# A two-block float32 transformer kernel: attention score products moved between the chunks of the weight units, and GpSimd's residue subtraction in two instructions

## The chip, the cores and the metric

One core of one Trainium2 chip runs the whole program. The metric is the device time in microseconds (us); lower is better. TensorE's clock has two levels here, 2.4 GHz and 1.2 GHz; the profile gives the granted clock of a stretch as a share of the full one, so 0.50 is 1.2 GHz.

## The reference

A first block (banded attention, a feed-forward part, a linear recurrence, a second feed-forward part) is not touched. The second block has two layers over 512 tokens of width 1024. The part of each layer that the change touches, cut down:

```python
h = rms_norm_2(x, mix_norm_g[layer])
proj = h @ w_in[layer]                       # 1024 x 2720
da_q, da_k, da_v, sb_q, sb_k, sb_v, c_q, c_kv, k_r = jnp.split(proj, pts, axis=-1)
# differential attention, 4 heads, two maps m of 64 columns each
q = rms_norm_2(q, q_g); k = rms_norm_2(k, k_g)
p = softmax(where(mask, q @ k.T * 64**-0.5 + bias, -inf))     # p[:, :, m]
a = p[:, :, 0] - lam * p[:, :, 1]
y_a = rms_norm_2(a @ v, subln_g) * (1.0 - lam_init)
y_b = stick_breaking(sb_q, sb_k, sb_v, out_g)                 # 4 heads of 64
y_c = latent_attention(c_q, c_kv, k_r, ...)                   # 4 heads of 96
x = x + concat([y_a, y_b, y_c]) @ w_out[layer]
```

Memory attention and a feed-forward part of width 4096 follow in each layer.

## The kernel before

Every large product is done in **units**: 128 output columns of a weight matrix, 1024 rows deep, 512 KB. SyncE loads a unit into one of four slots; ScalarE rounds it to a high part (`w_hi`, line 1236, in `split`), GpSimd subtracts to get the residue (`w_lo`, line 625), and TensorE does eight chunks (`k`) of three matmuls of 512 columns (`three`, lines 664, 665, 670 and, for the last chunk, 667). VectorE then takes the result from its PSUM bank. ScalarE splits a unit two ahead, in `output`, before it waits for the current one.

The queues of the engines are written out by hand, so the order of the text is the order of the work, and engines meet only at semaphores. In the second block, `layer(i)` is written once for each engine and runs in a loop of two.

In the differential attention stage, each head has three units (queries, keys, values). Their results are scaled (`scaled`, line 2212), squared on ScalarE, and summed over features by a float32 matmul with a block of ones (`head_sum`, line 938); ScalarE makes the reciprocal root (`head_rstd`, lines 1529 and 1531), VectorE multiplies (`head_norm`, line 2197), and both split the result into `qh, ql, kh, kl`. Then TensorE does eight score products (four row tiles of widths 128 to 512, two maps) into four half buffers `wide`. VectorE adds the bias and takes the maximum (lines 2263, 2265), ScalarE the exponential (1605), VectorE the weights (2269 to 2277). TensorE turns the weights (lines 691 and 693), ScalarE and VectorE split them (`turned_a`, 1569 and 2228), and TensorE multiplies by the values (`weigh_values`); VectorE copies that out (`take_output`, 2234), and it is normed.

Before the change these score products stand in a row after the three units of their head. The turning and weighing of head h stand between the units of head h+1, and after the last head they stand alone. The stick-breaking stage follows (3 units, then `sb_heads`, which takes four units as arguments and does them beside its scores), then the latent stage (`mla_sums`, `mla_lo`, `mla_hi`).

## Time and profile before

| | us |
|---|---|
| median of 3 runs | 3552.71 |
| lowest and highest | 3547.65, 3557.38 |
| profiled execution, its own time | 3550.04 |
| its span | 3548.2 |
| TensorE busy (share of the span) | 3166.5 (89%) |
| VectorE, ScalarE, GpSimd busy | 1626.1, 1455.8, 759.2 |
| mean granted clock | 0.927 |

The span is from the first to the last instruction. The first block ends near 1790 us; layer 0 of the second block runs from there to about 2667 us and layer 1 from there to the end.

### The profile page before, as it was taken

How to read it: one execution, taken by the hardware profiler on the slowest of the kernel's cores; microseconds unless marked ns; L12 is line 12 of the kernel's file. 1: busy time of each engine (PE TensorE's matmuls, PEld its weight loads, DVE VectorE, ACT ScalarE, POOL GpSimd, SP SyncE). 2: the span in 40 equal slices, each digit the busy share in tenths (PEclk: the TensorE clock that was granted, in tenths of full speed). 3: DMA queues.
4: the chain of work that ended last, by engine and by line, in shares of the span. 5: the costliest groups of instructions: out<-in, count | busy, mean ns of one | idle time of the engine just before them, and what ended most of it. 6: DMA issues, size and time to landing. Idle time of an engine off the chain costs nothing.

```text
span 3548.2 us, 43654 instructions
## 1 busy us (share of the span) xinstructions
PE 3166.5 (89%) x13571; PEld 2479.1 (70%) x13571; DVE 1626.1 (46%) x2425; ACT 1455.8 (41%) x2128; POOL 759.2 (21%) x320
## 2 busy tenths in 40 slices
PE   7999999799997757999968978699998897879998
PEld 5788887588885545888746756488876664658887
DVE  4544544666565437565556344421125535351113
ACT  3333333433344545343344555432334455442323
POOL 1233232000002310000021212144432111214442
PEclk8999999899998878999978989799998898979999
DMA  8322222233331212333221211133332111213332
GB/s 201 96 86 78 66 86 60 76 96 96 94 90 42 74 45 83 93 93 95 65 78 36 55 48 42 30 95 93 92 88 85 48 53 33 60 29 93 94 94 77
DMA packets 486165, 269.41 MB, mean 76 GB/s; under 512 B 9418, under 2 KB 477458, under 8 KB 485620
## 3 DMA queue, kind: packets, MB, share of 16 engines
q1 hardware_dynamic: 479236, 255.85, 25.6%
q10 hardware_dynamic: 6768, 11.62, 1.0%
q8 instruction: 77, 1.26, 0.2%
q14 instruction: 84, 0.69, 0.1%
HBM read 264.12 MB, written 12.21 MB: 78 GB/s over the span
## 4 chain that ended last, share of the span: by engine, by line
issue 54%; PE 29%; POOL 11%; DVE 3%; ACT 2%; DMA 0%; SPq 0%; POOLq 0%; ACTq 0%; DVEq 0%
POOL s_w_lo L625 11%; PE acc L664 8%; PE acc L665 8%; PE acc L670 7%; PE acc L667 1%; PE wide L691 1%; PE misc L938 1%; PE misc L665 0%; PE misc L664 0%; PE misc L670 0%; PE wide L664 0%; DMA s_raw<-attn_w_qkv 0%; SPq L520 0%; DVE s_sc L2022 0%; POOLq L102 0%
## 5 line engine op out<-in xcount | busy, mean ns | idle before, releaser
L625 POOL TENSOR_TENSOR s_w_lo<-s_raw,s_w_hi 128x1024 fp32r<-128x1024 f32 x316 | 759.0, 2402 | 2760.3 <-ACT s_w_hi L1236 2755.2
L664 PE MATMUL acc<-s_h_hi,s_w_hi 128*128 128x512 f32 (+1 forms) x2128 | 873.5, 410 | 119.5 <-POOL s_w_lo L625 44.4
L665 PE MATMUL acc<-s_h_lo,s_w_hi 128*128 128x512 f32 (+1 forms) x2128 | 847.0, 398 | 0.0
L670 PE MATMUL acc<-s_h_hi,s_w_lo 128*128 128x512 f32 (+1 forms) x1862 | 741.3, 398 | 0.0
L664 PEld LDWEIGHTS acc<-s_h_hi,s_w_hi 128*128 128x128 f32 x2128 | 409.1, 192 | 238.2 <-issue 73.0
L1236 ACT ACTIVATE s_w_hi<-s_raw 128x1024 fp32r<-128x1024 f32 x388 | 411.7, 1061 | 387.1 <-DVE s_x L2527 210.9
L665 PEld LDWEIGHTS acc<-s_h_lo,s_w_hi 128*128 128x128 f32 x2128 | 410.5, 193 | 94.9 <-issue 7.1
L670 PEld LDWEIGHTS acc<-s_h_hi,s_w_lo 128*128 128x128 f32 x1862 | 358.6, 193 | 83.9
L664 PE MATMUL acc<-s_hid_hi,s_w_hi 128*128 128x512 f32 x752 | 297.4, 395 | 0.0
L665 PE MATMUL acc<-s_hid_lo,s_w_hi 128*128 128x512 f32 x752 | 297.3, 395 | 0.0
L670 PE MATMUL acc<-s_hid_hi,s_w_lo 128*128 128x512 f32 x658 | 260.0, 395 | 0.0
L664 PE MATMUL acc<-s_h_hi,s_w_hi_f 128*128 128x512 f32 x432 | 177.2, 410 | 20.9 <-DVE s_h_lo L1875 11.1
L665 PE MATMUL acc<-s_h_lo,s_w_hi_f 128*128 128x512 f32 x432 | 173.5, 402 | 0.0
L2517 DVE SCALAR_TENSOR_TENSOR s_u<-acc,s_rstd 128x512 f32<-128x512 f32 x64 | 44.3, 692 | 267.2 <-PE acc L667 257.9
L664 PEld LDWEIGHTS acc<-s_hid_hi,s_w_hi 128*128 128x128 f32 x752 | 141.5, 188 | 33.8
L665 PEld LDWEIGHTS acc<-s_hid_lo,s_w_hi 128*128 128x128 f32 x752 | 141.5, 188 | 33.7
L670 PE MATMUL acc<-s_h_hi,s_w_lo_f 128*128 128x512 f32 x378 | 151.8, 402 | 0.0
L2100 DVE SCALAR_TENSOR_TENSOR s_cv<-s_up,s_cols,s_cv 128x512 f32<-128x512 f32 x192 | 144.1, 750 | 6.1
L1416 ACT ACTIVATE s_cv<-s_up,s_cols 128x512 f32<-128x512 f32 x96 | 78.6, 818 | 163.8 <-DVE s_up L2090 160.2
L670 PEld LDWEIGHTS acc<-s_hid_hi,s_w_lo 128*128 128x128 f32 x658 | 123.8, 188 | 29.6
L2527 DVE TENSOR_TENSOR s_x<-s_x,acc 128x512 f32<-128x512 f32 x48 | 33.0, 688 | 222.1 <-PE acc L667 222.1
L1816 ACT ACTIVATE s_hd<-s_u 128x512 f32<-128x512 f32 x64 | 40.5, 633 | 190.3 <-DVE s_u L2517 189.8
(395 smaller groups left out, 4875.3 us busy)
## 6 DMA issues: line engine op xcount, KB each, us to landing
s_raw<-w_ff SPq DMA_DIRECT2D x128, 512.0 KB, 4.0
s_raw<-ffn_w_up SPq DMA_DIRECT2D x96, 512.0 KB, 3.9
s_raw<-attn_w_qkv SPq DMA_DIRECT2D x72, 512.0 KB, 3.6
s_raw<-ffn_w_down SPq DMA_DIRECT2D x48, 512.0 KB, 3.9
s_raw<-w_in SPq DMA_DIRECT2D x44, 512.0 KB, 4.0
s_raw<-lru_w_in SPq DMA_DIRECT2D x16, 512.0 KB, 3.9
s_raw<-w_out SPq DMA_DIRECT2D x16, 512.0 KB, 4.0
s_raw<-attn_w_o SPq DMA_DIRECT2D x8, 512.0 KB, 4.1
```

The lines of the kernel that those rows point to most:

```text
L625: pool.tensor_tensor(w_lo_of[w][:], raw_b[s][:], w_hi_of[w][:].bitcast(F32), ALU.subtract).then_inc(sems["unit_ready"], 1)
L664: mm(out, ahi, bhi, start=start, stop=False, **kw)
L665: mm(out, ahi, blo, start=False, stop=False, **kw)
L667: mm(out, alo, bhi, start=False, stop=stop, **kw).then_inc(sems[sem], 1)
L670: mm(out, alo, bhi, start=False, stop=stop, **kw)
L691: nc.tensor.transpose(*args)
L938: mm(*args, start=p == 0, stop=True).then_inc(sems["stat_full"], 1)
L1236: fn((w_hi_a if count.ring == "A" else w_hi_b)[w][:], raw_b[s][:], ACT.Copy).then_inc(sems["hi_split"], 1)
L1416: fn(cv[:, s, :], up[:, s, 2:2 + S], ACT.Identity, bias=cols[:, bass.ds(b * KC + v, 1)], scale=cols[:, bass.ds(b * KC + w, 1)]).then_inc(s ...
L1816: fn(hd2[:, n % 2, :], u2[:, n % 2, :], ACT.Square).then_inc(sems["sq32"], 1)
L2100: stt(cv[:, s, :], up[:, s, tap:tap + S], cols[:, bass.ds(b * KC + w, 1)], cv[:, s, :], ALU.mult, ALU.add).then_inc(sems[sem], 1)
L2517: stt(u2[:, n % 2, :], o[:], 0.0, rstd[:], ALU.max, ALU.mult).then_inc(sems["acc_freed"], 1)
```

## The change

The order of TensorE's, ScalarE's and VectorE's work in the attention part of a layer is written anew; nearly the same instructions are issued. Units are done one head ahead: the first three come alone, and from then on the score products, the sums and the turns of head h stand between the chunks of the next three units (`beside_queries`, `beside_keys`, `beside_values`; `k` is the chunk in front of which a piece stands). What is left of the last head stands beside the first common unit. In the stick-breaking stage one unit fewer stands between the two pairs. In the latent stage, the two sums of squares are done first and the second has a bank of its own. In the second block, GpSimd subtracts each unit in two instructions of 512 columns instead of one of 1024.

```diff
+            def unit_by_halves():
+                pool.wait_ge(sems["hi_split"], count("hi_split"))
+                s, h = count.slot(), KC // 2
+                pool.tensor_tensor(w_lo_b[s][:, 0:h, :], raw_b[s][:, 0:h, :], w_hi_b[s][:, 0:h, :].bitcast(F32), ALU.subtract)
+                pool.tensor_tensor(w_lo_b[s][:, h:, :], raw_b[s][:, h:, :], w_hi_b[s][:, h:, :].bitcast(F32),
+                                   ALU.subtract).then_inc(sems["unit_ready"], 1)
...
                 for _ in range(RING_B):
-                    unit(w_hi_b, w_lo_b)
+                    unit_by_halves()
...
+                def last_head(k):
+                    if k == 1:
+                        da_turn(TT - 1)
+                    if k == 4:
+                        weigh_values()
+                def beside_queries(h):
+                    def before(k):
+                        if h > 0:
+                            last_head(k)
+                        if k == 5:
+                            turn_v(1)
+                        if k == 6:
+                            pe.wait_ge(sems["hn_lo"], count("hn_lo", 2))
+                            da_scores(0)
+                            da_scores(1)
+                        if k == 7:
+                            da_scores(2)
+                def beside_keys(h):
+                    def before(k):
+                        if k == 2 and h > 0:
+                            head_sum(ONES, first=1)
+                        if k < 5:
+                            da_scores(3 + k)
+                def beside_values(h):
+                    def before(k):
+                        if k == 1 and h < HEADS_2 - 1:
+                            head_sum(HALVES)
+                        if k == 4 and h < HEADS_2 - 1:
+                            head_sum(HALVES, first=1)
+                        if k > 4:
+                            da_turn(k - 5)
...
                 for h in range(HEADS_2):
...
-                    unit_of(h_hi, h_lo)
-                    head_sum(HALVES)
-                    if h:
-                        turn_a()
-                    unit_of(h_hi, h_lo)
-                    head_sum(HALVES)
-                    if h:
-                        weigh_values()
-                    turn_v()
...
-                turn_a()
-                weigh_values()
-                head_sum(ONES)
+                    next_unit(beside_queries(h))
+                    next_unit(beside_keys(h))
+                    next_unit(beside_values(h))
...
-                sb_heads(next_unit, lambda scores: unit_of(h_hi, h_lo, before=scores), next_unit, next_unit)
+                sb_heads(last_sum_and_unit, next_unit, next_unit, next_unit)
                 next_unit()
                 head_sum(HALVES)
-                next_unit()
                 head_sum(ONES, parts=2)
+                turn_v()
...
                 def mla_sums():
+                    head_sum(ONES, MLA_W, squared="mla_sq")
+                    pe.wait_ge(sems["mla_sq"], count("mla_sq"))
...
+                    mm(bank[count.bank()][0:MLA_W, :], square[0:MLA_W, ONES, 0:MLA_W], sq[0:MLA_W, 1, :], start=True,
+                       stop=True).then_inc(sems["acc_full"], 1)
...
-                    head_sum(ONES, MLA_W, squared="mla_sq")
-                    head_sum(ONES, MLA_W, first=1, squared="mla_sq")
```

VectorE's text of a head in the changed kernel (ScalarE's follows it piece by piece):

```diff
+                for h in range(HEADS_2):
+                    da_scores(h, range(0, 3))
+                    take_unit(0)
+                    da_scores(h, range(3, 8))
+                    take_unit(1)
+                    if h > 0:
+                        da_output(h - 1)
+                    da_weights()
+                    if h < HEADS_2 - 1:
+                        da_queries()
+                        turned_a(0)
+                        head_norm([(tn[:, 1, :], tn[:, 1, :], 0)], "da_k_norm_g_2")
+                        turned_a(1)
+                        head_lo(kl[:], tn[:, 1, :], kh[:])
...
+                    turned_a(2)
+                    values()
+                    last_head()
```

Here is TensorE's queue where the scores of the first head begin, before the change (`s_kh` and `s_qh` are the high parts of keys and queries, `wide0` a score buffer):

```order
L938 MATMUL misc<-s_sq,s_square 128x512
L102 REGISTER_ALU x2
L691 MATMUL misc<-s_square,s_vt2 128x128 x3
L693 MATMUL misc<-s_square,s_vt2 128x128
L102 REGISTER_ALU x2
L664 MATMUL wide0<-s_kh,s_qh 128x128
L665 MATMUL wide0<-s_kl,s_qh 128x128
L667 MATMUL wide0<-s_kh,s_ql 128x128
```

The same place on TensorE in the changed kernel (`acc1` is the bank of the next head's query unit):

```order
L701 MATMUL misc<-s_square,s_vt2 128x128 x3
L703 MATMUL misc<-s_square,s_vt2 128x128
L674 MATMUL acc1<-s_h_hi,s_w_hi3 128x512
L675 MATMUL acc1<-s_h_lo,s_w_hi3 128x512
L680 MATMUL acc1<-s_h_hi,s_w_lo3 128x512
L102 REGISTER_ALU x2
L674 MATMUL wide0<-s_kh,s_qh 128x128
L675 MATMUL wide0<-s_kl,s_qh 128x128
L677 MATMUL wide0<-s_kh,s_ql 128x128
```

A chunk of the next unit now stands between the turned values and the first score product, and more chunks between the later ones.

TensorE's queue where the latent stage's sums begin, before the change (`acc0` gets the rotated queries, `misc` the sums):

```order
L1133 MATMUL misc<-s_tn,s_square 96x512
L102 REGISTER_ALU
L1089 MATMUL acc0<-s_sd,s_square 96x512
L1090 MATMUL acc0<-s_vt2,s_square 96x512
L102 REGISTER_ALU x2
L938 MATMUL misc<-s_sq,s_square 96x512
L102 REGISTER_ALU x2
L938 MATMUL misc<-s_sq,s_square 96x512
```

The same place on TensorE in the changed kernel:

```order
L1190 MATMUL misc<-s_tn,s_square 96x512
L102 REGISTER_ALU x2
L948 MATMUL misc<-s_sq,s_square 96x512
L102 REGISTER_ALU x2
L1141 MATMUL acc0<-s_sq,s_square 96x512
L102 REGISTER_ALU
L1148 MATMUL acc1<-s_sd,s_square 96x512
L1149 MATMUL acc1<-s_vt2,s_square 96x512
```

Both sums have moved ahead of the rotated product, and the second writes its own bank.

## Rows read from the trace of the kernel before

**Rows 1.** Busy time by stretch: differential attention of layer 0, start of latent stage.

```profile
core 0: us, PE busy (x) PEld busy (x) DVE busy (x) ACT busy (x) POOL busy (x), PEclk, DMA share, GB/s
1798.10:1963.80 165.70, 142.92 (x591) 108.44 (x592) 91.17 (x166) 77.39 (x148) 38.89 (x16) 0.84 0.24 68
2071.50:2106.00 34.50, 19.58 (x50) 8.38 (x49) 14.80 (x20) 15.07 (x24) 5.09 (x3) 0.65 0.18 52
```

**Rows 2.** TensorE's waits, 1797 to 1966 us: total us, times, longest.

```profile
PE acc L664 <- POOL s_w_lo L625: 27.7, 1, 27.7
PE wide L664 <- DVE s_kl L2202: 8.2, 4, 2.3
PE wide L664 <- DVE s_sd L2263: 5.2, 3, 2.0
```

**Rows 3.** Timeline of TensorE, layer 0: start us, us, instruction, idle before.

```profile
1836.53 0.40 PE L667 MATMUL acc<-s_h_hi,s_w_lo 128*128 128x512 f32 x1
...
1842.13 0.40 PE L667 MATMUL acc<-s_h_hi,s_w_lo 128*128 128x512 f32 x1
...
1849.90 1.02 PE L938 MATMUL misc<-s_sq,s_square 128*128 128x512 f32 x2
...
1852.63 0.51 PE L691 MATMUL misc<-s_square,s_vt 128*128 128x128 f32 x3
...
1855.02 0.43 PE L664 MATMUL wide<-s_kh,s_qh 64*128 64x128 f32 x2 [1.77 <-DVE s_kl L2202]
...
1888.17 0.58 PE L664 MATMUL wide<-s_kh,s_qh 64*128 64x128 f32 x2 [2.34 <-DVE s_kl L2202]
...
1963.65 0.33 PE L996 MATMUL wide<-s_qh,s_kh 64*128 64x128 f32 x1
```

**Rows 4.** Timeline of VectorE in the second head.

```profile
1866.03 0.20 DVE L2269 RECIPROCAL s_sm<-s_sm 128x8 f32<-128x8 f32 x1 [0.88 <-ACT s_sd L1605]
...
1869.40 2.78 DVE L2277 SCALAR_TENSOR_TENSOR s_sd<-s_sd,s_sm 128x512 f32<-128x512 f32 x1
...
1879.57 0.69 DVE L2202 SCALAR_TENSOR_TENSOR s_ql<-s_tn,s_qh 128x512 fp32r<-128x512 f32 x1 [0.70 <-ACT s_qh L1536]
```

**Rows 5.** Timeline of GpSimd in the second head.

```profile
1868.94 2.70 POOL L625 TENSOR_TENSOR s_w_lo<-s_raw,s_w_hi 128x1024 fp32r<-128x1024 f32 x1 [15.99 <-ACT s_w_hi L1236]
```

**Rows 6.** Timeline of ScalarE in the second head.

```profile
1867.79 1.07 ACT L1236 ACTIVATE s_w_hi<-s_raw 128x1024 fp32r<-128x1024 f32 x1 [0.18 <-ACT s_rs L1531]
...
1876.27 0.69 ACT L1529 ACTIVATE s_rs<-misc,s_eps 128x512 f32<-128x512 f32 x1 [0.40 <-PE misc L938]
1876.98 0.63 ACT L1531 ACTIVATE s_rs<-s_rs 128x512 f32<-128x512 f32 x1
```

**Rows 7.** Busy time by stretch after two of TensorE's stalls; columns as in rows 1.

```profile
1888.00:1892.00 4.00, 2.56 (x15) 2.27 (x17) 2.41 (x8) 1.72 (x4) 0.00 (x0) 0.52 0.39 114
...
1896.00:1900.00 4.00, 4.00 (x13) 2.79 (x13) 2.95 (x7) 2.63 (x7) 0.00 (x0) 0.70 0.00 2
...
2054.00:2056.00 2.00, 2.00 (x12) 1.94 (x10) 1.30 (x4) 1.68 (x3) 0.00 (x0) 0.64 0.00 0
```

**Rows 8.** Timeline of TensorE between the two stick-breaking pairs.

```profile
2020.82 1.02 PE L936 MATMUL misc<-s_sq,s_square 128*128 128x512 f32 x2
...
2024.29 0.32 PE L996 MATMUL wide<-s_qh,s_kh 64*128 64x128 f32 x1
```

**Rows 9.** Timeline of ScalarE between the two pairs.

```profile
2017.57 1.30 ACT L1520 ACTIVATE s_sq<-s_cq 128x512 f32<-128x512 f32 x2
```

**Rows 10.** Timeline of TensorE at the start of the latent stage.

```profile
2093.60 2.02 PE L1089 MATMUL acc<-s_sd,s_square 96*96 96x512 f32 x2 [6.03 <-DVE s_vt L2396]
...
2106.00 0.32 PE L1102 MATMUL wide<-s_h_hi 96*128 96x128 f32 x1 [1.31 <-DVE s_h_lo L2202]
```

**Rows 11.** Timeline of VectorE at the same place.

```profile
2088.98 2.71 DVE L2387 TENSOR_TENSOR s_tn<-s_tn,s_sd 32x512 f32<-32x512 f32 x1
```

**Rows 12.** Busy time by stretch in the feed-forward part; columns as in rows 1.

```profile
2350.00:2450.00 100.00, 100.00 (x431) 80.82 (x430) 18.66 (x27) 29.95 (x36) 43.21 (x18) 1.00 0.34 97
```

**Rows 13.** Groups of GpSimd's instructions: count, busy us, mean ns, idle before.

```profile
L2559 POOL MEMSET const-float32-1.0<- 128x1 f32 x1 | 0.1, 99 | 0.0
```

More of the change, by code:

```diff
@@ L2446, in layer @@
                         mla_norm(0)
-                    turned_a()
+                    for q in range(TT):
+                        turned_a(q)
                 ys(range(3, 7))
```

321 lines of the change are left out of this document (188 added, 133 removed).

## The prediction, made before the run

> **What bounds the kernel now.** I read the busy time by stretch first. Over the differential attention of layer 0 and three further units (1798.1 to 1963.8 us), TensorE is busy 142.9 of 165.7 us at a mean granted clock of 0.84, VectorE 91.2, ScalarE 77.4, GpSimd 38.9 [rows 1]. So TensorE sets the time, but it is neither fully fed nor at full clock, and no other engine is near its own limit. TensorE's waits tell the two gaps of each head: 8.2 us in four waits for the split keys, 5.2 us in waits for VectorE to free a score buffer [rows 2]. The 27.7 us wait for GpSimd in that list is the gap between the blocks, which the change leaves alone. The timeline gives the pitch: from the first score product of one head to that of the next, 1888.17 - 1855.02 = 33.1 us [rows 3].
>
> TensorE's floor for a head comes from the same rows. A unit at full clock is 1842.13 - 1836.53 = 5.60 us [rows 3], so a chunk is 0.70 and a 512-column matmul 0.233. A sum and a weighing together take 1852.63 - 1849.90 = 2.7 us [rows 3]; I take 0.9 and 1.8. The score products of a head are 3 x 2 x (128+256+384+512) = 7680 columns, 3.5 us at that rate, and 14 turns are an estimated 1.5 us. A head is 3 units 16.8, three sums 2.7, weighing 1.8, scores 3.5, turns 1.5: **26.3 us** against 33.1 measured. The rest is waiting and low clock: after a 2.34 us wait at 1888.17 the clock is 0.52, and 0.70 still in the slice from 1896 [rows 3, 7].
>
> **The change, step by step.** In the steady state a head becomes a loop of two legs. *TensorE's leg* runs from the start of the last head's weighing to the end of the key unit: 1.8 + the rest of the query unit (4 chunks, 2.8) + turned values 0.4 + key unit 5.6 + sum 0.9 + scores 3.5 = 15.0 us. *VectorE's and ScalarE's leg* runs from the end of the key unit to the next weighing, because the weights of the head are made only after that unit is taken. It is: take the unit 0.7; norm the last output 0.9; the weights, which took 6.15 us from the reciprocal to the end of the last product, 2.0 of them blocked [rows 4], so 4.1; a block by GpSimd, taken at 1.6; query norm 0.8, its high part 0.65, first turned tile 0.35; ScalarE's two steps of the key root 1.4 [rows 6]; key norm 0.8, high 0.7, low 0.8 (0.69 and a handover [rows 4]); third turned tile 0.55; values 0.7; fourth turned tile 0.75 on ScalarE and 0.8 on VectorE. Sum **15.6 us**. TensorE has only 26.3 - 15.0 = 11.3 us of work to do meanwhile, so it stalls 4.3 us before each weighing. The stall has moved: late next is the fourth turned tile, behind the keys.
>
> Such a stall drops the clock. The nearest rows bound the loss: after a 3.2 us stall near 2051 the clock was back in the slice from 2054 (0.64), a loss near 1.4 us; after 1888 it took until about 1898.4, near 5 us [rows 7]. Here dense chunks follow the stall, as after 2051, and some of the sparse score products too, so I take 2.3. A middle head is 15.0 + 15.6 + 2.3 = 32.9 us: hardly less than 33.1. The gain is at the two ends.
>
> The walk through layer 0, all in us. Three units, three sums and a start at low clock: 1798.1 + 19.5 + 2.2 = 1819.8. Queries and keys of head 1 with the scores of head 0: 15.1, to 1834.9. Leg without the last output: 15.1, weighing at 1850.0. Then 17.3 to the end of keys, 15.6 to the weighing, twice over: 1867.3, 1882.9, 1900.2, 1915.8, and 17.3 to 1933.1. In the last head two plain splits take the place of the two norms and roots: 12.4, weighing at 1945.5. Then 1.8 + 2.8 + 0.4 + 1.4 of clock: **1951.9**. Before, the first stick-breaking score stands at 1963.65 [rows 3]: 11.7 us earlier, with one unit more done.
>
> **Between the two stick-breaking pairs** that unit is missing as cover. Before, from that first score to 2024.29 [rows 8] is 60.6 us. After: less the unit 5.6, plus the last head's sum 0.9, plus a wait for ScalarE's root and two squares (1.30 [rows 9], and 1.6 for the root and handovers: 2.9), plus 1.5 of clock loss: 60.3. The 11.7 becomes 12.0, nearly untouched.
>
> **Latent stage.** From 2071.5 to 2106.0 the clock averages 0.65 [rows 1]. TensorE waits 6.03 us for the rotated queries at 2093.60, then does both products, a sum, a wait and a second sum, and the first score is at 2106.00 [rows 10]. Now the sums fill the wait and their roots are ready when the products end (2093.6 + 3.6 = 2097.2). VectorE then needs a product and two lows, 2.7: score near 2099.9, 6.1 us earlier. For the three later heads each sum no longer waits for ScalarE to read the other: an estimated 0.9 each, 2.8 together. Bounds: nothing, if the score waits for the turned weights instead; 12 if every wait goes. I take 8.9.
>
> **GpSimd's halves.** One subtraction of 1024 columns takes 43.21 / 18 = 2.40 us [rows 12]. No row shows one of 512. Below, two halves cost 2.40 together; above, each costs nearly a whole one, 4.8 a unit, which is still under TensorE's 5.60, so it stays covered in the feed-forward part. Uncovered is only the first unit of a layer, up to 2.4 each. The fixed part is bounded by a MEMSET of one column, 0.1 us [rows 13]; I take 0.1 a layer, 0.2 in all.
>
> What halves could give is seen where VectorE's product of two SBUF tiles took 2.78 us at 1869.40, while GpSimd's subtraction ran from 1868.94 to 1871.64, and in a rope step of 2.71 us [rows 4, 5, 11]. A half would let VectorE in 1.2 us sooner at most: 7 legs x 1.2 = 8.4 us. I count under 0.5 a leg, since in the weights such products follow each other and the second half can stop the next one.
>
> The Trainium skill, in "SBUF — State Buffer", section "Who interferes with whom", says that a VectorE instruction with two SBUF inputs and a GpSimd instruction that reads SBUF exclude each other for a whole instruction, by order of issue. The trace agrees (2.78 us against 0.75). By that rule alone the halves would be worth up to the 8.4 us where VectorE has one such product to do, and nothing in a row of them; it also lets VectorE hold up the second half.
>
> **Sum.** A layer gains 12.0 + 8.9 = 20.9, two 41.8, less 0.2: 41.6. The profiled execution took 3550.0 (span 3548.2), 2.7 under the median of the runs, so 3508.4 there and **3511** as a median.
>
> **Rivals.**
> *The ends and the latent stage gain, the middle heads stay level* (the forecast, 3490 to 3530): 0.55.
> *TensorE stays fed.* If VectorE's leg is near 11.3 us, the clock holds too. The walk is then at TensorE's floor, 23.5 us earlier a layer: 3511 - 47 = 3464. Half of it is 3488. For it: VectorE is busy only 55% of the stretch. Against: the leg is a chain, not a load. 3460 to 3490: 0.2.
> *Long low clock.* If each stall costs 5 us as at 1888, a layer loses 2.7 x 3.75 = 10 more: 3531; with half of the latent gain gone, 3540. 0.16.
> *Slower.* The same stall, but the clock stays low over TensorE's whole leg: 15.0 lost, not 2.3, in three heads, 38 a layer, against the gain of 20.9: 3511 + 76 = 3587. It turns slower when a stall costs 2.3 + 20.9 / 3.75 = 7.9 us, so some 16 us at 1.2 GHz; the longest here was 10. 0.05.
> *The stall is the same size and the extra unit gives nothing*, because the second pair waits on ScalarE instead: within 0.3% of now: 0.04.
>
> A measurement tells 0.3%, about 11 us, from no change. Faster by more: 0.55 + 0.2 + 0.16 = 0.91, same 0.04, slower 0.05. The range takes in the forecast and most of both neighbours: 3476 to 3538.
>
> **What would show it.** In the changed profile: score products every 32 to 34 us in the middle heads; a wait of about 4 us before each weighing, released by the turned tile (line of `turned_a`), with clock 0.5 behind it; first stick-breaking score near 1952; a wait of 3 us at the two-part sum between the pairs; first latent score 6 us sooner after its products; GpSimd instructions of 1.2 us and a longest VectorE weight product near 1.6. I am wrong if the head pitch is 28 or below (VectorE's leg is shorter than my sum of steps) or above 36 (the clock).

## The result, and the profile after

| | before | after |
|---|---|---|
| median of 5 runs each, us | 3549.73 | 3534.45 |
| lowest and highest | 3547.65, 3557.38 | 3534.09, 3539.23 |
| ratio, 95% interval | | 0.9956 [0.9944, 0.9968] |
| profiled execution, its span | 3550.04, 3548.2 | 3534.43, 3532.4 |
| mean granted clock | 0.927 | 0.936 |
| GpSimd busy | 759.2 | 791.9 |

Faster by 15.3 us (0.44%). The forecast was a gain of some 40 us, 3511. The time lies inside the forecast range (3476 to 3538), in the part that belonged to the third case, and the gain is under half of what was forecast. The sum of steps failed; which step is the question below.

The lines shift in the changed kernel: 664, 665, 670 are 674, 675, 680 now; 667 is 677; 693 is 703; 938 is 948; `turned_a` on VectorE is 2320, the weights 2360 and 2362, `head_norm` 2290; GpSimd's halves are 642 and 643.

TensorE's waits over the same stretch as [rows 2] (columns: engine, tile, line, who released it, us in total, times, longest):

```profile
PE acc L674 <- DVE s_al L2320: 14.2, 4, 4.4
PE wide L703 <- DVE s_sd L2362: 1.0, 1, 1.0
```

The waits for split keys and score buffers of [rows 2] are gone. One wait stands in their place, before each weighing, for VectorE's low part of the last turned tile. That much is as forecast (line, place and 4 us). Here are the weighings of the first two heads, and VectorE's leg before the second of them:

```profile
1850.48 0.50 PE L674 MATMUL acc<-s_ah,s_vh 128*128 128x512 f32 x1 [3.66 <-DVE s_al L2320]
...
1885.71 0.53 PE L674 MATMUL acc<-s_ah,s_vh 128*128 128x512 f32 x1 [4.39 <-DVE s_al L2320]
```

```profile
1870.15 0.69 DVE L2305 TENSOR_TENSOR s_tn<-acc,s_rstd 128x512 f32<-128x512 f32 x1 [1.56 <-PE acc L677]
1871.08 1.51 DVE L2290 SCALAR_TENSOR_TENSOR s_yo<-s_od,s_cols,s_rs 128x512 f32<-128x512 f32 x1 [0.24 <-DVE s_tn L2305]
...
1876.68 0.75 DVE L2362 SCALAR_TENSOR_TENSOR s_sd<-s_sd,s_sm 128x512 f32<-128x512 f32 x1
...
1884.96 0.69 DVE L2320 TENSOR_TENSOR s_al<-wide,s_ah 128x512 fp32r<-128x512 f32 x1 [0.74 <-ACT s_ah L1624]
```

VectorE's leg, from the end of the key unit (1870.11) to the weighing at 1885.71, is 15.6 us: the forecast figure. (It is 14.9 in the head before and 12.5 in the last one, where 12.4 was forecast.) TensorE's leg, 1850.48 to 1870.11, is 19.6 us where 17.3 was forecast. So the surplus is TensorE's own work, in a stage in which it was taken to have slack. It shows in the score products between chunks:

```profile
1864.08 0.39 PE L680 MATMUL acc<-s_h_hi,s_w_lo 128*128 128x512 f32 x1
1864.40 0.49 PE L674 MATMUL wide<-s_kh,s_qh 64*128 64x512 f32 x1
1864.73 0.39 PE L675 MATMUL wide<-s_kl,s_qh 64*128 64x512 f32 x1
1864.96 0.39 PE L677 MATMUL wide<-s_kh,s_ql 64*128 64x512 f32 x1
1865.29 0.50 PE L674 MATMUL acc<-s_h_hi,s_w_hi 128*128 128x512 f32 x1
1865.62 0.39 PE L675 MATMUL acc<-s_h_lo,s_w_hi 128*128 128x512 f32 x1
1865.85 0.40 PE L680 MATMUL acc<-s_h_hi,s_w_lo 128*128 128x512 f32 x1
1866.18 0.50 PE L674 MATMUL wide<-s_kh,s_qh 64*128 64x512 f32 x1
```

Read the steps between starts (the durations overlap). A 512-column matmul steps 0.23, but four steps here are 0.32 or 0.33: last chunk matmul to first score matmul (64.08 to 64.40), first to second score matmul, last score matmul to the chunk (64.96 to 65.29), first to second of the chunk. Four times 0.10: an excursion from 128-row products to 64-row ones and back costs 0.39 us on top of the columns. From score to score it is 1866.18 - 1864.40 = 1.78, where a chunk (0.70) and three 512-column matmuls (0.70) make 1.40. By the same steps a score of 256 columns costs 0.74, one of 384 costs 0.92, one of 512 costs 1.08, and the two of 128 together 0.68; a head is 0.68 + 2 x (0.74 + 0.92 + 1.08) = **6.2 us, where the forecast had 3.5**.

The turns, which are 128-row products, cost far less beside their columns: two of them between two chunks move the next chunk from 0.70 to 0.92 us, which is their columns (0.12) and 0.10.

The price was already in the trace of the kernel before. Its stick-breaking scores are 64-row products too, and the second group of a pair stands between the chunks of a unit:

```profile
1980.49 0.40 PE L670 MATMUL acc<-s_h_hi,s_w_lo 128*128 128x512 f32 x1
1980.82 0.38 PE L996 MATMUL wide<-s_qh,s_kh 64*128 64x256 f32 x1
1981.04 0.28 PE L997 MATMUL wide<-s_ql,s_kh 64*128 64x256 f32 x1
```

From the chunk to the score it is 0.33 where the columns take 0.23, and from the first score matmul to the second 0.22 where 256 columns take 0.12: the same two steps of 0.10. The differential scores of before, in a row with the two maps next to each other, were even cheaper than the rate of 128-row products:

```profile
1925.47 0.79 PE L664 MATMUL wide<-s_kh,s_qh 64*128 64x512 f32 x1
...
1926.26 0.79 PE L664 MATMUL wide<-s_kh,s_qh 64*128 64x512 f32 x1
```

At half clock a 512-column matmul steps 0.43, so three would take 1.28; the other map's product starts after 0.79. The last four products of that head (5376 columns, 4.5 us at that rate) ran from 1924.30 to 1927.83, in 3.5 us. So the change took products that overlapped in pairs and made most of them stand alone. The Trainium skill, "TensorEngine Tiling (Array Packing)", section "Tiling Modes", says that a change of tiling mode drains TensorE, and that different tiles can work in parallel. The trace agrees with both: the first would be the 0.39 us, the second is the 0.79 above and the paired version below.

The other places that the forecast named, in the order of the program: the two-part sum between the stick-breaking pairs, the clock behind it, and the start of the latent stage.

```profile
2015.13 1.49 PE L946 MATMUL misc<-s_sq,s_square 128*128 128x512 f32 x2 [2.92 <-ACT s_sq L1577]
...
2092.02 2.02 PE L1141 MATMUL acc<-s_sq,s_square 96*96 96x512 f32 x2 [2.29 <-DVE s_vt L2521]
...
2099.95 0.32 PE L1159 MATMUL wide<-s_h_hi 96*128 96x128 f32 x1 [0.28 <-DVE s_h_lo L2295]
```

```profile
core 0: us, PE busy (x) PEld busy (x) DVE busy (x) ACT busy (x) POOL busy (x), PEclk, DMA share, GB/s
...
2014.00:2018.00 4.00, 2.87 (x4) 0.87 (x4) 0.59 (x1) 0.97 (x2) 0.00 (x0) 0.72 0.22 65
2018.00:2022.00 4.00, 3.07 (x11) 2.08 (x10) 1.73 (x3) 2.70 (x5) 0.00 (x0) 0.50 0.00 0
...
2030.00:2034.00 4.00, 4.00 (x13) 3.19 (x12) 2.14 (x3) 2.66 (x5) 0.00 (x0) 0.65 0.01 2
```

The wait is the 2.9 us of the forecast, but the clock is down for some 17 us behind it; before the change it was 1.00 in every slice for 88 us from the first stick-breaking score on. In layer 1, with the same instructions and the same wait, half clock came in two pieces, some 10 us together by the granted clock of its slices.

**Where the time went, stage by stage**, from TensorE's timeline (start = first matmul of a layer; each figure is the time from the milestone before it, layer 0 / layer 1, us):

| milestone | before | forecast | after |
|---|---|---|---|
| first stick-breaking score | 165.5 / 164.4 | 153.8 | 163.4 / 162.4 |
| first score of the second pair | 60.6 / 60.6 | 60.3 | 60.8 / 60.5 |
| rotation product | 61.3 / 61.4 | as before | 64.6 / 61.8 |
| first latent score | 20.5 / 20.4 | 14.4 | 15.0 / 15.0 |
| three later latent heads | 46.5 / 46.4 | 43.7 | 45.2 / 45.2 |
| output projection | 18.0 / 17.9 | as before | 19.7 / 16.2 |
| sum | 372.4 / 371.2 | 351.4 | 368.7 / 361.0 |

The rest of a layer and of the program is the same within 0.2 us; the first block ended 1.9 us sooner, which the change does not touch. Of the 26.9 us by which the two layers miss the forecast, the first line holds 18.2, two thirds; the rest is 3.7 at the rotation product, 4.2 in the latent lines together, and 0.7 for the second pair, with 1.7 more in one output projection and 1.7 less in the other.

Each figure comes from one profile. Where two versions below have the same order up to the first stick-breaking score, their profiles differ there by up to 0.9 us in two cases and by 2.6 and 0.6 in the third (the subtraction whole, and the order alone). Differences of the milestones below 1 to 2 us are not clear of that.

### The profile page after: what moved, and what is told of

Its sections match the earlier page's. It is cut to its first block, busy times and chain, and to the rows that moved or that the text cites. A ratio compares the mean times of both kernels' runs of the same rounds, so it can differ in the third digit from the quotient of the medians.

```text
span 3532.4 us, 43795 instructions
## 1 busy us (share of the span) xinstructions
PE 3174.3 (90%) x13571; PEld 2468.7 (70%) x13571; DVE 1620.0 (46%) x2425; ACT 1455.0 (41%) x2128; POOL 791.9 (22%) x528
## 4 chain that ended last, share of the span: by engine, by line
issue 54%; PE 29%; POOL 11%; DVE 3%; ACT 2%; SPq 0%; DMA 0%; POOLq 0%; ACTq 0%; DVEq 0%
PE acc L674 8%; PE acc L675 8%; PE acc L680 7%; POOL s_w_lo L643 5%; POOL s_w_lo L642 4%; POOL s_w_lo L625 2%; PE acc L677 1%; PE wide L701 1%; PE misc L675 0%; PE misc L674 0%; PE misc L680 0%; PE wide L674 0%; DMA s_raw<-attn_w_qkv 0%; SPq L520 0%; DVE s_sc L2115 0%
## 5 line engine op out<-in xcount | busy, mean ns | idle before, releaser
L674 PE MATMUL acc<-s_h_hi,s_w_hi 128*128 128x512 f32 (+1 forms) x2128 | 885.7, 416 | 118.7 <-DVE s_h_lo L2275 37.5
L642 POOL TENSOR_TENSOR s_w_lo<-s_raw,s_w_hi 128x512 fp32r<-128x512 f32 x208 | 268.2, 1289 | 1652.6 <-ACT s_w_hi L1293 1650.1
L625 POOL TENSOR_TENSOR s_w_lo<-s_raw,s_w_hi 128x1024 fp32r<-128x1024 f32 x108 | 258.7, 2396 | 1059.8 <-ACT s_w_hi L1293 1056.4
L643 POOL TENSOR_TENSOR s_w_lo<-s_raw,s_w_hi 128x512 fp32r<-128x512 f32 x208 | 273.5, 1315 | 0.0
```

Source lines behind the costliest of these rows:

```text
L625: pool.tensor_tensor(w_lo_of[w][:], raw_b[s][:], w_hi_of[w][:].bitcast(F32), ALU.subtract).then_inc(sems["unit_ready"], 1)
L642: pool.tensor_tensor(w_lo_b[s][:, 0:h, :], raw_b[s][:, 0:h, :], w_hi_b[s][:, 0:h, :].bitcast(F32), ALU.subtract)
L643: pool.tensor_tensor(w_lo_b[s][:, h:, :], raw_b[s][:, h:, :], w_hi_b[s][:, h:, :].bitcast(F32), ALU.subtract).then_inc(sems["unit_ready"], 1)
L674: mm(out, ahi, bhi, start=start, stop=False, **kw)
```

## Experiments

All times are medians of 4 to 11 runs, and each ratio is to the kernel before, run beside it (its medians were 3553.16 in the first group, 3549.89 in the second, 3556.31 in the third, 3555.85 in the fourth, so kernels of different groups are compared to a few us only; where medians and ratios differ, both are given).

### First group: the score products, the halves, the latent order

**All 128 rows.** The score products of both maps over all 128 rows of queries and keys; each map's scores are thereby the sum over both, a changed computation of the same length.

```diff
-                    three(o[:, 0:w], qh[half(m), r], ql[half(m), r], kh[half(m), 0:w], kl[half(m), 0:w],
+                    three(o[:, 0:w], qh[:, r], ql[:, r], kh[:, 0:w], kl[:, 0:w],
```

> The changed kernel with each score product of the differential attention contracted over all 128 rows of queries and keys instead of the 64 rows of its map, same columns, same places (so its logits mix both maps; part of the computation is changed). Theory A (a product of 64 rows that stands alone between chunks of 128 rows costs some 0.38 us over its columns: the step from one score to the next was 1.44, 1.62 and 1.78 us for 256, 384 and 512 columns, where a chunk is 0.70 and the columns 0.35, 0.52 and 0.70): each of the seven insertions loses that, 2.7 us a head, 21 us over 8 heads, so about 20 us (0.6%) below the changed kernel's 3534. Rival B (any insertion with its own wait and buffer costs this, whatever its rows): no change, within 3 us.

Measured 3529.46, ratio 0.9937 [0.9923, 0.9950]. The extra steps are gone: from a 512-column score to the next it is 1.40 us.

```profile
1867.13 0.39 PE L674 MATMUL wide<-s_kh,s_qh 128*128 128x512 f32 x1
...
1868.53 0.40 PE L674 MATMUL wide<-s_kh,s_qh 128*128 128x512 f32 x1
```

First stick-breaking score at +154.8 / +154.3: the forecast's 153.8, with nothing changed but the row count. Yet the whole is only 5 us faster than the changed kernel by the medians, 7 by the ratios. In the profile the two layers are 17.7 us shorter up to their output projections, but the first block, which is the same text, ended 6.5 us later than in the profile of the changed kernel: it ends between 1796 and 1805 us in these profiles. So one profile of each kernel carries some us that the change has no part in.

**In pairs.** The two maps' products of one row tile back to back, one excursion for both.

```diff
-                        if k == 7:
-                            da_scores(2)
...
-                        if k < 5:
-                            da_scores(3 + k)
+                        if k in (0, 2, 4):
+                            da_scores(2 + k)
+                            da_scores(3 + k)
```

> The changed kernel with the score products in four pairs (both maps of a tile next to each other) instead of one pair and six alone: 0,1 before chunk 6 of the query unit, the others before chunks 0, 2 and 4 of the key unit. Theory A1 (a fixed price for each insertion of 64 rows): three insertions fewer, 3 x 0.38 x 8 = 9 us faster than the changed kernel. Theory A2 (products of the two maps run side by side when adjacent, as their steps of 0.78 us for three of 512 columns at the low clock before the change suggest, against 1.28 for 128 rows): up to 2.8 us a head, 20 us faster. Rival B (the score work is not on the path): no change.

Measured 3516.72, ratio 0.9896 [0.9881, 0.9911].

```profile
1865.49 0.50 PE L674 MATMUL wide<-s_kh,s_qh 64*128 64x512 f32 x2
1865.84 0.40 PE L675 MATMUL wide<-s_kl,s_qh 64*128 64x512 f32 x2
1866.06 0.40 PE L677 MATMUL wide<-s_kh,s_ql 64*128 64x512 f32 x2
1866.39 0.50 PE L674 MATMUL acc<-s_h_hi,s_w_hi 128*128 128x512 f32 x1
```

The "x2" rows hold a matmul of each map; the pair takes 0.90 us, what a single one took (0.89). The two maps lie on different row halves and run side by side. By the steps, a head's scores fall to 3.4 us, and the first stick-breaking score stands at +153.2 / +154.5. The forecast walk comes out once the scores have their forecast price. (The profiled execution took 3524.36, 8 us over the median of its kernel.)

**GpSimd's subtraction whole** in the otherwise changed kernel.

```diff
-                    unit_by_halves()
+                    unit(w_hi_b, w_lo_b)
```

> The changed kernel with GpSimd's subtraction in the second block in one instruction of 1024 columns again. Theory A: in the middle heads VectorE's output norm and a small step are held 1.35 us by the two halves (1.51 for 0.75 and 0.82 for 0.23); a whole one from 1870.8 holds it about 0.7 us longer, in 3 legs of each layer, and up to 1.1 in the rope step: 4 to 6 us slower than the changed kernel. Rival B: the halves give the full 1.2 us in 7 legs: 8 us slower or more. Rival C: the halves give nothing: within 2 us.

Measured 3544.53, ratio 0.9974 [0.9964, 0.9983]. In this order the halves are worth 10 us by the medians, 6 by the ratios. The milestones find 1.2 / 1.8 us of it up to the stick-breaking stage (0.5 us a head: weighings 35.6 apart, not 35.2) and 0.7 / 1.0 at the first latent score, 4.7 in two layers; only the spacing of the weighings and the latent score, which agree in both layers, are clear of the differences between profiles. The intervals of the two ratios overlap a little. The rest is not located.

**The latent order alone** on the kernel before.

```diff
                 def mla_sums():
+                    head_sum(ONES, MLA_W, squared="mla_sq")
+                    pe.wait_ge(sems["mla_sq"], count("mla_sq"))
+                    mm(bank[count.bank()][0:MLA_W, :], square[0:MLA_W, ONES, 0:MLA_W], sq[0:MLA_W, 1, :], start=True,
+                       stop=True).then_inc(sems["acc_full"], 1)
...
-                    head_sum(ONES, MLA_W, squared="mla_sq")
-                    head_sum(ONES, MLA_W, first=1, squared="mla_sq")
```

> The kernel before with the new order of the latent stage alone (sums first, second sum in its own bank, key split before query split). Theory A (the trace after: first latent score 5.4 us sooner after the rotation product, the later heads between 0.5 later and 3 sooner): 5 to 8 us a layer, 10 to 16 us faster than before, so most of the 15 us that the whole change gives. Rival B (my forecast of 8.9 a layer): 18 us faster. Rival C (it is given back by the output projection): under 5 us.

Measured 3541.91, ratio 0.9966 [0.9953, 0.9979]: 11 us, three quarters of the whole gain of the change.

### Second group: what pairs save, halves alone, the stall

**Pairs on one half.** The paired version with both maps on the first 64 rows.

```diff
-                    three(o[:, 0:w], qh[half(m), r], ql[half(m), r], kh[half(m), 0:w], kl[half(m), 0:w],
+                    three(o[:, 0:w], qh[half(0), r], ql[half(0), r], kh[half(0), 0:w], kl[half(0), 0:w],
```

> Edit: the paired version (the two maps' score products back to back between two chunks), with both maps on the first 64 rows of queries and keys instead of one on each half; the scores of the second map are thereby those of the first, a changed part of the computation, with the same shapes, waits and order. It asks what the gain of the pairs was: the saved entries into and out of a 64-row stretch, or the two row halves at work side by side. Theory A (both count, side by side most): a pair of 512 columns takes 6 x 0.233 + 0.39 = 1.8 us instead of 0.90, so a head's scores cost 15360 columns... that is 2 x 3.5 = 7.0 us less the column count already halved, worked out as 7680 columns at 0.233 per 512 = 3.5, plus 4 entries of 0.39 = 5.1 us, against 3.3 in the paired version and 6.2 in the changed kernel. Then first stick-breaking score about 1.8 x 4 = 7 us a layer later than paired, less what the stall takes back: some 8 to 13 us slower than paired, near 3528. Theory B (entries alone): same as paired, 3517, with a pair of 512 at 0.9. Theory C: a change between products is itself the price, whatever the half: each of 6 matmuls pays, near 3535.

Measured 3528.61, ratio 0.9943 [0.9930, 0.9957]: theory A.

```profile
1865.98 0.49 PE L674 MATMUL wide<-s_kh,s_qh 64*128 64x512 f32 x1
...
1866.54 0.39 PE L677 MATMUL wide<-s_kh,s_ql 64*128 64x512 f32 x1
1866.78 0.39 PE L674 MATMUL wide<-s_kh,s_qh 64*128 64x512 f32 x1
...
1867.57 0.50 PE L674 MATMUL acc<-s_h_hi,s_w_hi 128*128 128x512 f32 x1
```

The pair takes 1.59 us instead of 0.90, and inside it, from one score to the next of the same shape, there is no extra step (66.54 to 66.78). So the price is one of the crossing, not of each matmul, and pairing saved twice: half of the crossings, and half of the columns. First stick-breaking score at +160.2 / +159.1, between the two.

**Halves alone** on the kernel before.

```diff
-                    unit(w_hi_b, w_lo_b)
+                    unit_by_halves()
```

> Edit: the kernel before with the second block's subtraction in two instructions of 512 columns, and nothing else. The changed kernel with the whole subtraction was 7 to 10 us slower than with halves. Theory A (the halves let VectorE in sooner wherever it waits behind GpSimd on TensorE's path, and cost nothing): 5 to 10 us faster than before, ratio 0.997 to 0.9985; the longest weight product of VectorE falls from 2.78 to about 1.6 us. Theory B (they pay only where VectorE's leg sets the end, which is the changed order's doing): within 2 us of before. Theory C (recorded forecast for the halves, a 0.2 us loss and under 0.5 us a leg): within 3 us of before as well, with TensorE's pitch of heads at 33.1 unchanged.

Measured 3553.11, ratio 1.0010 [1.0001, 1.0019]: nothing, or 3 us lost. The place of [rows 4] and [rows 5] shows what the halves did there, VectorE first and GpSimd behind it:

```profile
1870.28 1.67 DVE L2287 SCALAR_TENSOR_TENSOR s_sd<-s_sd,s_sm 128x512 f32<-128x512 f32 x1
1871.86 1.78 DVE L2207 SCALAR_TENSOR_TENSOR s_yo<-s_od,s_cols,s_rs 128x512 f32<-128x512 f32 x1
```

```profile
1869.80 1.59 POOL L642 TENSOR_TENSOR s_w_lo<-s_raw,s_w_hi 128x512 fp32r<-128x512 f32 x1 [15.97 <-ACT s_w_hi L1246]
1871.35 1.74 POOL L643 TENSOR_TENSOR s_w_lo<-s_raw,s_w_hi 128x512 fp32r<-128x512 f32 x1
```

Where one VectorE product lost 2.0 us before, two lose 0.9 and 1.0: each half stops one. GpSimd's halves, 1.28 us undisturbed, take 1.59 and 1.74, being stopped in turn.

**The stall filled.** 16 matmuls ahead of each weighing in the changed kernel; nobody reads their results.

```diff
+                def fill(n):
+                    pe.wait_ge(sems["misc_act"], count("misc_act"))
+                    count("misc_act", -1)
+                    for _ in range(n):
+                        mm(misc[:], w_hi_b[count.slot()][:, 0, :], h_hi[:, 0, :], start=True, stop=True)
...
                     if k == 4:
+                        fill(16)
                         weigh_values()
```

> Edit: the changed kernel with 16 matmuls of 512 columns into the spare bank ahead of each weighing, whose results nobody reads (extra work, nothing left out), 3.7 us of work at full clock in a stall of 4.4. Theory A (the stall costs its length and then half clock: in the changed kernel, from 1851.85 to 1855.2, 3.4 us in which half is lost, 1.7 us): the weighing starts at the same time, the clock stays 1.00 behind it, each middle head is 1.7 us shorter (35.2 to 33.5) and the last one some 1 us; 2 x (3 x 1.7 + 1) = 12 us faster than the changed kernel, near 3522. Theory B (the clock falls with or without them, or the leg of VectorE only takes the time back): within 3 us of the changed kernel. Theory C (the extra work makes the weighing late where the stall is short, as 1.75 us in the last head): 2 x 2 us slower there, so 3526 to 3530.

Measured 3534.29, ratio 0.9952 [0.9938, 0.9965]: as the changed kernel. Behind the stall the clock of the changed kernel, then of this one:

```profile
1852.00:1856.00 4.00, 4.00 (x16) 3.22 (x15) 0.69 (x1) 0.60 (x1) 0.00 (x0) 0.58 0.50 137
```

```profile
1852.00:1856.00 4.00, 4.00 (x29) 3.24 (x27) 1.17 (x2) 1.00 (x2) 0.40 (x1) 1.00 0.51 133
```

The stall did cost clock: the weighings now stand 33.6 apart, not 35.2, and the stage is 5.0 / 3.9 us shorter. But later stretches of layer 1 are longer: the rotation 64.3 instead of 61.8, the output projection 19.9 instead of 16.2. In layer 0 they are as in the changed kernel (64.6 and 19.7), and there the 5.0 us stay; the rest of the difference is the first block, which ended 1.8 us later. Theory A was right for the stage and wrong for the whole.

**Weighing later.** The paired version, the weighing before chunk 6, the turned values before 7, the score pairs in the key unit.

```diff
-                    if k == 4:
+                    if k == 6:
                         weigh_values()
...
-                        if k == 5:
+                        if k == 7:
                             turn_v(1)
...
-                        if k in (0, 2, 4):
-                            da_scores(2 + k)
-                            da_scores(3 + k)
+                        if k in (0, 1, 3, 5):
+                            first = (0, 2, None, 4, None, 6)[k]
+                            da_scores(first)
+                            da_scores(first + 1)
```

> Edit: the paired version with the weighing in front of chunk 6 instead of 4 of the next query unit, turned values in front of chunk 7, and all score pairs between the chunks of the key unit (in front of 0, 1, 3 and 5, the output's sum at 3). Theory A (a head is TensorE's leg behind the weighing plus VectorE's leg behind the key unit, 17.2 + 15.6 in the paired version): two chunks, 1.4 us, move from the leg to the stall, which shrinks from 4.7 to about 3.3; each head 1.4 shorter, also the last: 2 x 4 x 1.4 = 11 us faster than the paired version, near 3506, first stick-breaking score 5 us a layer earlier. Theory B (the last score pair, now in front of chunk 5 of the key unit, makes ScalarE's exponentials late, so that VectorE's leg grows by what TensorE's shrinks): no difference to the paired version within 3 us. Theory C (the wait for the split keys is no longer covered): a new wait in front of the first pair, slower than paired.

Measured 3508.97, ratio 0.9884 [0.9869, 0.9899]. Some 8 us less than the paired version by the medians, 4 by the ratios, 11 expected. The first stick-breaking score stands at +145.0 / +145.7. The weighings stand 30.5 and 30.3 apart in layer 0, 30.5 and 31.8 in layer 1, and the stalls of the middle heads are 2.3 to 2.9 us. At the first of them the clock in the slice with the stall and behind it stays 1.00:

```profile
1855.74 0.50 PE L674 MATMUL acc<-s_ah,s_vh 128*128 128x512 f32 x1 [2.27 <-DVE s_al L2318]
```

```profile
1854.00:1858.00 4.00, 2.26 (x14) 2.09 (x15) 1.03 (x3) 0.60 (x2) 2.50 (x2) 1.00 0.03 7
1858.00:1862.00 4.00, 4.00 (x27) 2.79 (x26) 2.54 (x7) 2.15 (x6) 0.00 (x0) 1.00 0.50 133
```

It stays up at four of the six (stalls of 2.27, 2.72, 2.29 and 2.85 us). At the other two (2.82 and 2.73) it does not; here is the first of these, with steps of 0.43 between matmuls of 512 columns:

```profile
1916.53 0.80 PE L674 MATMUL acc<-s_ah,s_vh 128*128 128x512 f32 x1 [2.82 <-DVE s_al L2318]
1917.12 0.63 PE L675 MATMUL acc<-s_al,s_vh 128*128 128x512 f32 x1
1917.55 0.63 PE L680 MATMUL acc<-s_ah,s_vl 128*128 128x512 f32 x1
```

So the length of the stall alone does not decide: 2.73 us cost clock and 2.85 did not. Against the same head of the other layer, each of the two is 1.3 to 1.5 us longer.

### Third group: the order alone, later still

**The order alone.** The new differential and stick-breaking order on the kernel before, with latent stage and subtraction as before (all of `beside_queries`, `beside_keys`, `beside_values` in, the other two edits out).

> Edit: the kernel before with the new order of the differential and stick-breaking stages alone; latent stage and GpSimd's whole subtraction as before. The recorded forecast gives this part 24 us. The price found for the score products (2.7 us a head, 21.6 in two layers) leaves little. Theory A (the order alone is nearly worthless, its gain eaten by the score products' price): the changed kernel with the whole subtraction was 8.6 us faster than before, the latent order alone 11.3: near +2 us against before, within 0.15%. Theory B (parts do not add; order alone gains what the changed kernel shows beyond the latent part): 4 to 8 us faster than before.

Measured 3569.47, ratio 1.0034 [1.0022, 1.0046]: **slower by 13 us** (12 by the ratio), which neither theory had. First stick-breaking score +167.2 / +164.8, a little later than before. And the three later latent heads take 49.5 / 52.3 us instead of 46.5, though that text is the old one: in layer 0 the clock is down in the slices behind the first latent score (2108.53), where before it was at 1.00 (2104 to 2120).

```profile
2108.00:2112.00 4.00, 3.48 (x15) 3.48 (x16) 3.25 (x6) 1.54 (x4) 0.00 (x0) 0.58 0.00 2
2112.00:2116.00 4.00, 4.00 (x9) 2.35 (x9) 1.59 (x4) 2.02 (x7) 0.00 (x0) 0.50 0.00 0
```

**Later still**: the weighing before chunk 0 of the key unit, turned values before 1, pairs before 1, 2, 4, 5.

```diff
-                    if k == 6:
+                    if k == 6 and last:
                         weigh_values()
...
+                        if k == 0 and h > 0:
+                            weigh_values()
+                        if k == 1:
+                            turn_v(2)
...
-                        if k in (0, 1, 3, 5):
+                        if k in (1, 2, 4, 5):
```

> Edit: the weighing later once more, in front of chunk 0 of the key unit in heads 1 to 3 (still in front of chunk 6 of the common unit for the last), turned values in front of chunk 1, score pairs in front of 1, 2, 4 and 5, the output's sum at 4. Theory A (TensorE's leg shortens by two more chunks, 1.4 us, and the stall of 2.3 to 2.8 us shrinks to about 1): three legs x 1.4 x 2 = 8 us faster than the version with the weighing at 6 (3509), near 3501. Theory B (the score pairs now stand so close before the end of the key unit that VectorE and ScalarE work at their adds, maxima and exponentials after it, and VectorE's leg grows by 1.4 or more): same or slower than 3509; the interval from the end of the key unit to the weighing then is over 15.6.

Measured 3518.41, ratio 0.9891 [0.9874, 0.9907], 8 us slower than the next kernel, run beside it.

```profile
PE acc L674 <- POOL s_w_lo L643: 32.3, 4, 27.9
PE misc L948 <- ACT s_rs L1584: 5.2, 3, 2.1
...
PE acc L674 <- DVE s_al L2319: 0.4, 1, 0.4
```

In the middle heads the turned tile no longer ends the wait. Two other waits stand in its place. Of the first row 27.9 us is the gap between the blocks; of the other 4.4, two waits of 2.0 and 1.9 stand before weighings, for the low part of the key unit: at the first of them GpSimd's second half ends at 1856.23 and the weighing starts at 1856.55, while VectorE's turned tile was there at 1855.34. GpSimd had started late, released by ScalarE's high part of that unit. The other is for ScalarE's root at the sums (5.2 in three). The leg moved, as in theory B, but to ScalarE and GpSimd.

**Weighing at 6, stall filled** (10 matmuls).

```diff
                     if k == 6:
+                        fill(10)
                         weigh_values()
```

> Edit: the version with the weighing at chunk 6 and 10 matmuls of 512 columns ahead of each weighing whose results nobody reads (2.3 us of extra work in a stall of 2.3 to 2.8). There the clock was 1.00 in all four-microsecond windows around the stall. Theory A (a stall that short costs no clock): no difference to 3509 within 3 us. Theory B (clock is lost elsewhere for it): 3 to 8 us faster. Theory C (filled stages give time back in later stages through the clock, as the filled changed kernel seemed to, 9 us gained up to the stick-breaking stage in two layers and none in the whole): the stage the same, the whole slower by 3 to 6.

Measured 3510.49, ratio 0.9869 [0.9852, 0.9886]; first stick-breaking score +145.4 / +145.8 against +145.0 / +145.7. In the whole it is 1.5 us slower than the unfilled one by the medians and 5 faster by the ratios, of which the stage shows nothing: here the spacing of the weighings is 30.5 and 30.3 in both layers, but the last head, whose stall was only 0.4, is longer (28.9, unfilled 28.6 / 27.2).

**Weighing at 6, subtraction whole.** The edit of the third experiment, in reverse place.

> Edit: the version with the weighing at chunk 6, with GpSimd's subtraction whole again. Halves alone on the kernel before were worth nothing (+3 us); with the changed order they were worth 7 to 10. Theory A (halves pay where VectorE's leg sets the time, as here, by about 1.2 us a leg that has one meeting): 6 to 10 us slower than 3509. Theory B (which of the two helps depends on where the meeting falls, and here it falls elsewhere): within 3 us.

Measured 3514.07, ratio 0.9880 [0.9863, 0.9897]: 4 us slower than the filled one beside it, with intervals that overlap. In one leg a single VectorE product took 2.33 us, 0.35 in the kernel before. What halves are worth here is not clear of the noise.

### Fourth group: the wait between the pairs

**Filled between the pairs**, 12 matmuls ahead of the two-part sum, in the version with the weighing at 6.

```diff
+                if past := count("acc_freed", 0, lag=count.banks - 1):
+                    pe.wait_ge(sems["acc_freed"], past)
+                for _ in range(12):
+                    mm(bank[count.bank()][:], h_hi[:, 0, 0:P], h_hi[:, 0, :], start=True, stop=True)
                 head_sum(ONES, parts=2)
```

> Edit: the version with the weighing at chunk 6 and, between the stick-breaking pairs ahead of the two-part sum, 12 matmuls of 512 columns (2.8 us) into the next bank, whose results nobody reads; they lie in a wait of 2.9 us. Theory A (the low clock between the pairs comes from that wait, which the removed unit used to cover): no half clock between the pairs, the second pair 1 to 1.5 us sooner, the rotation up to 3 us sooner after it; 4 to 8 us faster than 3509. Theory B (the low clock comes all the same, from the 0.9 us wait and the sparse products behind it, only later): within 2 us of 3509.

Measured **3502.32**, ratio 0.9847 [0.9829, 0.9864], the fastest of all: 7 us under the version without the fill by the medians of different groups, 13 by the ratios. Below, the version without the fill, then with it, in the same stretch:

```profile
2010.00:2014.00 4.00, 4.00 (x16) 2.86 (x15) 3.41 (x5) 3.21 (x8) 0.00 (x0) 0.71 0.00 2
2014.00:2018.00 4.00, 4.00 (x8) 1.70 (x7) 1.27 (x3) 3.62 (x8) 0.00 (x0) 0.50 0.00 0
```

```profile
2010.00:2014.00 4.00, 4.00 (x18) 2.58 (x18) 3.41 (x6) 3.21 (x8) 0.00 (x0) 1.00 0.01 2
2014.00:2018.00 4.00, 4.00 (x16) 2.93 (x16) 1.13 (x3) 3.62 (x8) 0.00 (x0) 1.00 0.00 0
```

The second pair comes at +59.1 instead of +60.7, the rotation at +60.4 instead of +61.6 (layer 0), and +59.1 for +60.6 and +60.2 for +64.1 in layer 1: 8.2 us in all. Theory A.

**Both filled** in the changed kernel: 16 ahead of each weighing, 12 between the pairs.

> Edit: the changed kernel with 16 matmuls ahead of each weighing (as before, 9 us gained in the stage and nothing in the whole) and 12 between the stick-breaking pairs. Theory A (the gain of the first was given back by the clock behind the wait between the pairs): with both filled the gain stays, 9 + 4 to 8 us: 3519 to 3525. Theory B (the time goes with the latent stage's own low clock, whose length changes from run to run of a kernel's order): within 3 us of 3534.

Measured 3527.31, ratio 0.9911 [0.9894, 0.9929]: 7 us below the changed kernel and below the one with only the weighings filled by the medians, 16 and 15 by the ratios. In layer 0 the stage is 4.3 shorter, the second pair 1.7, the rotation 1.6 (63.1, since half clock still falls in it, later), the output projection not at all (19.9). In layer 1 the four are 3.7, 1.4, 1.3 and 0.0. So at least half of the gain stays: between the theories by the medians, nearer to A by the ratios.

## Why the prediction was wrong

- **The step that failed is the price of the score products**: "7680 columns, 3.5 us at that rate". Between the chunks they take 6.2 us a head, 2.7 more, 10.7 us a layer, which is what the first milestone misses by (9.5 / 8.6) with the 0.6 a head that the clock took less. In two layers it is 21 us, of the 26.9 that they miss the forecast by. The rate was that of 128-row products; the products have 64 rows and now cross into and out of the weight stream seven times a head. Made 128-row (first experiment) or paired (second), the milestone lands within 1.1 us of the 153.8 forecast. Shown. The forecast kept no bound for this term, and both errors in it could have been read before: the price of a crossing at the stick-breaking scores (1980.49 to 1981.04), and the overlap of the two maps in a row (0.79 for 1.28 at half clock), which the new order gave up.
- **VectorE's leg** of 15.6 us: right as a sum, at 14.9 in the first head and 15.6 in the next two. **The stall** before the weighing: right in place, releaser and size (4.3 forecast, 4.4 measured in two of the middle heads, 3.7 in the first; 1.75 in the last).
- **The clock behind that stall**: 2.3 us forecast; half clock lasted 3.4 us, a loss of 1.7, and filling it gave 1.6 a head. The head pitch came out at 35.2, inside the 28 to 36 that the text allowed, and its forecast of 32.9 was met by the paired version (32.8 to 33.6).
- **Between the pairs**: the wait is the 2.9 us of the forecast, and the interval to the second pair is right (60.8 / 60.5 for 60.3). But the clock behind it stays down past that pair, and the rotation is 3.3 us late in layer 0 and 0.4 in layer 1. The forecast stopped its sum at the pair. Filling the wait kept the clock up in the version with the weighing at 6 (1.00 where it was 0.71 and 0.50), so there the wait is the cause; in the changed kernel it took away about half of the 3.3. This is a second, smaller miss.
- **Latent stage**: 5.5 us sooner at the first score, for 6.1. The second sum has a bank of its own, and yet waits 2.3 us for it (row of line 1141), since VectorE must first read the query product out of it, in the same instruction that the rotation waits for; the forecast had both sums done in the wait. The later heads gave 1.2, not 2.8: waits for VectorE's `kr` and for ScalarE's square took the rest (an argument from the waits, not tried).
- **The halves**: "under 0.5 us a leg" was right at 0.5 a head, and the reason given, that the second half can stop the next product, is what the kernel before shows when given halves alone (0.10% slower). In the changed order they seem to be worth more, about 5 us by milestones and 6 to 10 in the whole. The sum had 0.2 us for two instructions in place of one in the whole program; GpSimd takes 1.29 + 1.31 = 2.60 for each unit, where it took 2.40, and this is covered.
- **The rivals.** "TensorE stays fed" is refuted by the stalls. "Long low clock" named the range in which the time fell, by another cause; behind the weighings the clock was down 3.4 us (1851.9 to 1855.3), not 10. The low clock it speaks of came in the stick-breaking stage instead.
- **Open**: why gains in the first stage are partly handed back in later ones. The three parts do not add: order alone +13 us, latent alone -11, halves alone +3, together -15. What the profiles show is that half clock falls in other places, and for other lengths, even in the two layers of one kernel (17 and 10 us between the pairs in the changed kernel, 7 and 17 with the weighing at 6). Filling one wait ended it in one version and moved it in another. Part of what looks handed back is the first block, whose end differs by up to 8 us between profiles. With one profile of each kernel I can't say more.

## What to carry to other kernels

Before moving small matmuls in among large ones, look at their row counts: price each crossing from a row of that kind (another stage of the same kernel may have one), or group them so that they cross rarely, and put products of different row halves next to each other. A loop of two legs, each waiting for the other, is shortened by moving work out of TensorE's leg into its stall; the shorter stalls also cost clock less often (at two of the six middle heads, after all six in the changed kernel). One step further other engines end last. Splitting one engine's instruction to let another in did not pay where the other had two such instructions in a row (each half stopped one).

## What was not expected of the hardware

- Three 64-row matmuls between 128-row chunks cost 0.39 us beside their columns, in four steps of 0.10; 64-row products on different row halves, back to back, take the time of one (0.90 for 0.89).
- After each stall of 3.7 to 4.4 us ahead of the weighings the clock fell to half for some 3.4 us; after 2.3 to 2.9 us it stayed up four times and fell twice, with the same work behind it.
- 12 matmuls whose results nobody reads, set in a wait, made a kernel faster (3508.97 to 3502.32, in different groups; ratios 0.9884 and 0.9847).
- GpSimd and VectorE stop each other in both directions: halves of 1.28 us took 1.59 and 1.74, VectorE products of 0.75 took 1.67 and 1.78.
